# Norms whose roots are applied late, a token-major first norm, and attention in pairs of key groups, in a hybrid decoder layer

**Trace summary.** The page is one execution under the profiler, slowest core; times in us unless marked ns, Lnnn a source line. Parts: engine busy times, 40 slices in busy tenths (PEclk is TensorE's granted clock), DMA queues, the critical chain, the costliest instruction groups (busy, mean ns, idle before and its releaser), DMA issues.

```text
span 1313.7 us, 22572 instructions
## 1 busy us (share of the span) xinstructions
PE 1199.8 (91%) x9660; PEld 1043.3 (79%) x9660; DVE 575.9 (44%) x1037; ACT 388.5 (30%) x751; POOL 197.5 (15%) x271
## 2 busy tenths in 40 slices
PE   5899998977999998999999769899999999999696
PEld 4898888756545556768787569799999999999596
DVE  2667674542444554533323573632333332221542
ACT  3433453251223343202112311532232221111531
POOL 8786512600000001021004000000000000000000
PEclk8898999985556799967667979899999999999899
DMA  7333455402500001000000103222233332322021
GB/s 200 85 85 99 142 150 170 123 0 99 126 1 1 0 1 47 3 1 2 2 2 2 37 17 97 65 89 77 93 97 97 97 97 78 100 89 89 33 65 66
DMA packets 81112, 89.47 MB, mean 68 GB/s; under 512 B 12142, under 2 KB 75828, under 8 KB 79604
## 3 DMA queue, kind: packets, MB, share of 16 engines
q1 hardware_dynamic: 73792, 65.12, 16.5%
q0 software_dynamic: 5872, 16.49, 4.0%
q10 hardware_dynamic: 1348, 6.42, 1.3%
HBM read 78.72 MB, written 11.37 MB: 69 GB/s over the span
## 4 chain that ended last, share of the span: by engine, by line
PE 75%; DVE 13%; POOL 6%; issue 3%; ACT 2%; POOLq 1%; DMA 0%; DVEq 0%; ACTq 0%
PE psum L762 37%; PE psum L710 5%; PE psum L998 4%; PE psum L1040 4%; PE psum L795 3%; PE psum L1145 2%; PE psum L1152 2%; PE psum L889 1%; PE psum L1130 1%; PE psum L1036 1%; PE psum L1212 1%; POOL arena L533 1%; PE psum L1210 1%; PE psum L986 1%; PE psum L1010 1%
## 5 line engine op out<-in xcount | busy, mean ns | idle before, releaser
L762 PE MATMUL psum<-x_hi,w_hi 128*128 128x260 f32 x960 | 274.3, 286 | 12.4 <-DVE x_lo L1791 6.4
L762 PE MATMUL psum<-x_lo,w_hi 128*128 128x260 f32 x960 | 273.7, 285 | 0.0
L762 PE MATMUL psum<-x_hi,w_lo 128*128 128x260 f32 x960 | 272.6, 284 | 0.0
L762 PEld LDWEIGHTS psum<-x_hi,w_hi 128*128 128x128 f32 x960 | 182.4, 190 | 13.6 <-DVE x_lo L1791 6.9
L762 PEld LDWEIGHTS psum<-x_hi,w_lo 128*128 128x128 f32 x960 | 182.9, 190 | 0.0
L762 PEld LDWEIGHTS psum<-x_lo,w_hi 128*128 128x128 f32 x960 | 182.6, 190 | 0.1
L1784 DVE TENSOR_TENSOR w_lo<-ring,w_hi 128x2048 fp32r<-128x2048 f32 (+1 forms) x42 | 94.1, 2240 | 186.1 <-ACT w_hi L1337 186.1
L1337 ACT ACTIVATE w_hi<-ring 128x2048 fp32r<-128x2048 f32 (+1 forms) x42 | 78.4, 1868 | 119.1 <-PE psum L762 119.1
L710 PEld LDWEIGHTS psum<-ident,arena 128*128 128x128 f32 (+3 forms) x384 | 51.3, 166 | 73.5 <-issue 31.1
L710 PE MATMUL psum<-ident,arena 128*128 128x128 f32 (+3 forms) x384 | 77.7, 338 | 30.5 <-DMA arena<-in_x_sample 9.9
L762 PE MATMUL psum<-act_hi,w_hi 128*128 128x260 f32 x352 | 99.5, 283 | 0.0
(11 more groups left out here) (390 smaller groups left out, 2194.4 us busy)
## 6 DMA issues: line engine op xcount, KB each, us to landing
ring<-in_w_gate SPq DMA_DIRECT2D x11, 1024.0 KB, 5.2
ring<-in_w_up SPq DMA_DIRECT2D x11, 1024.0 KB, 5.4
ring<-in_w_down SPq DMA_DIRECT2D x8, 1024.0 KB, 4.9
ring<-in_w_in SPq DMA_DIRECT2D x14, 512.0 KB, 5.2
rwkv_factors<-arena ACTq DMA_DIRECT2D x4, 1024.0 KB, 7.1
ring<-in_cmp_w SPq DMA_DIRECT2D x4, 1024.0 KB, 6.1
arena<-rwkv_factors SPq DMA_DIRECT2D x4, 1024.0 KB, 8.4
ring<-in_w_ple_gate SPq DMA_DIRECT2D x4, 1024.0 KB, 4.9
```

Source lines behind the costliest of these rows:

```text
L762: mm(pss[h][:, 0:hi - lo], w[:, k, j * P:(j + 1) * P], x[:, k0 + k, lo:hi], start=(start and k == 0 and i == 0), stop=(stop and last))\
```

**Timings so far.**

- median of 3 runs: 1317.26 us
- profiled execution: 1315.34 us, span 1313.7 us
- TensorE busy: 1199.8 us (91%)
- DVE, ACT, POOL busy: 575.9, 388.5, 197.5 us
- mean granted TensorE clock: 0.877 of full speed
- DMA: 89.47 MB, 68 GB/s

**Task.**

```python
h = rmsnorm(x, norm_mix)                      # x * rsqrt(mean(x*x) + eps) * gain
q, kv, kw, gl, xr = split(h @ w_in)
o_nsa  = nsa_mixer(q, gl, kv, kw)             # attention, 8 heads, 2 key groups
o_rwkv, state, shift = rwkv_mixer(xr, ...)    # linear recurrence, 8 heads
x = x + concat([o_nsa, o_rwkv]) @ w_out
hf = rmsnorm(x, norm_ffn)
x = x + (silu(hf @ w_gate) * (hf @ w_up)) @ w_down
pg = sigmoid(rmsnorm(x, norm_ple) @ w_ple_gate)
x = x + pg * (p @ w_ple)
# nsa_mixer, for each head of 64 columns (group g holds heads g*4 .. g*4+3):
#   gate0 * softmax(q @ compressed_keys.T) @ compressed_values
# + gate1 * softmax(q @ selected_keys.T) @ selected_values     (causal)
# + gate2 * softmax(q @ window_keys.T)   @ window_values       (causal)
```

**Patch.**

**Load and first norm.** x arrives token-major, each tile of 128 tokens under its own semaphore, the single tokens first. ACT squares each tile with a running sum along the row and takes the root, DVE takes the reciprocal and scales the tile. The scaled tiles are transposed, the gain is applied on the way out of PSUM (ACT makes the high part, DVE the rest), and `first_chunk` goes through the first weight chunk with k outermost, 12 matmuls per k, the transposes of later k between them. The transposes of raw x come behind it; ACT copies them out. The parameters, the shift state and the first chunk (in four pieces) are loaded through SP's queue instead of ACT's. POOL clears a column of XR after its page gathers, behind a wait for xT.

**Attention.** 32 units (qt, r, v) hold both groups. Their scores stand side by side in two banks. The probabilities are not scaled: transposed, they become the stationary operand, and the moving operand is the values with a column of ones (`vaug`, 65 columns, made by POOL), so the sum comes out as column 65. DVE divides and multiplies by the gate when it adds the unit to `oq`, token-major (`out_unit`). The compressed values come once per block (`block_values`), and `mixed_turn` transposes the block's output. Scores run two units ahead.

**Norms before the FFN and before the last gate.** The product takes x times gain, without the root (`gained`, `rest_of_gained`). POOL sums the squares of the 8 tiles, one matmul with ones stands behind the first chunk (`summed_square`), and DVE multiplies each gate or up tile by the inverse root as it comes out of PSUM; Silu and Sigmoid run in place behind that. The last norm's p product stands directly behind p's transposes. w_out's input gets buffers of its own (o_hi, o_lo).

```diff
+            def first_chunk():
+
+                _, w1_, w2_ = split_parts(("xr", 0))
+                w1_, w2_ = (w.rearrange("p (k n) -> p k n", n=256) for w in (w1_, w2_))
+                groups = [f"xr{f}" for f in XR_PAIRS[0]]
+                pss = [[open_(f"{g}h{h}") for h in range(2)] for g in groups]
+                for k in range(KD):
+                    if k % 2 == 0:
+                        eng.wait_ge(*at(("first_lo", k // 2)))
+                    eng.wait_ge(*at("xnd_lo"))
+                    eng.wait_ge(*at(f"xnlo{k}"))
+                    for j, g in enumerate(groups):
+                        for h, (lo, hi) in enumerate(HALFS):
+                            for i, (w, x) in enumerate(((w1_, early_x_hi), (w2_, early_x_hi), (w1_, x_lo))):
+                                last = k == KD - 1 and i == 2
+                                names = [f"{g}h{h}"] if last else []
+                                if last and j == 1 and h == 1:
+                                    names.append(("used", ("xr", 0)))
+                                mm(pss[j][h][:, 0:hi - lo], w[:, k, j * P:(j + 1) * P], x[:, k, lo:hi], start=(k == 0 and i == 0), stop=last)\
+                                    .then_inc(pe.done, pe.tick(*names))
+                    if k < 4:
+                        bank_of[k + 4] = open_(f"xn{k + 4}")
+                        for t in range(QT):
+                            normal_turned(k + 4, t)
+
+            first_chunk()
             for k in range(KD):
                 ps = open_(f"x{k}")
...
+            def sum_of_squares(which):
+                pl.stage("ffn")
+                for k in range(KD):
+                    eng.wait_ge(*at(f"{which}sq{k}"))
+                    if k == 0:
+                        eng.tensor_copy(sqsum[:, :], sq[:, 0, :])\
+                            .then_inc(pl.done, pl.tick(f"{which}sum0"))
+                    else:
+                        eng.wait_ge(*pl.latest())
+                        eng.tensor_tensor(sqsum[:, :], sqsum[:, :], sq[:, k % 2, :], ALU.add)\
+                            .then_inc(pl.done, pl.tick(f"{which}sum{k}"))
+
...
+            def summed_square(which):
+
+                pe.stage("norm")
+                eng.wait_ge(*at(f"{which}sum{KD - 1}"))
+                for h, (lo, hi) in enumerate(HALFS):
+                    ps = open_(f"{which}ms{h}")
+                    mm(ps[:, 0:hi - lo], ones[:, :], sqsum[:, lo:hi], start=True, stop=True)\
+                        .then_inc(pe.done, pe.tick(f"{which}ms{h}"))
+                pe.stage("ffn")
+
...
+            units = [(qt, r, v) for qt in range(QT) for r in range(R) for v in range(2)]
             PER = len(units) // QT
-            AHEAD = 3
+            last_of = {"o": 7}
+
+            def open_out(name):
+                last_of["o"] = 13 - last_of["o"]
+                return open_(name, last_of["o"])

             def scores(i):
-                qt, r, g, v = units[i]
+                qt, r, v = units[i]
                 n = (qt + 1) * P
-                ps = open_(f"s{i}")
-                mm(ps[:, 0:n], qT[g * HD:(g + 1) * HD, r, qt * P:(qt + 1) * P], kT[g * HD:(g + 1) * HD, v, 0:n], start=True, stop=True)\
-                    .then_inc(pe.done, pe.tick(f"s{i}"))
+                for g in range(G):
+                    ps = open_(f"s{i}g{g}", 2 * (i % 2) + g)
+                    mm(ps[:, 0:n], qT[g * HD:(g + 1) * HD, r, qt * P:(qt + 1) * P], kT[g * HD:(g + 1) * HD, v, 0:n], start=True, stop=True)\
+                        .then_inc(pe.done, pe.tick(f"s{i}"))
...
+            def block_values(qt):
+                ps = open_out(f"ob{qt}")
+                for h2 in range(2):
+                    eng.wait_ge(*at(f"ptcs{qt}_{h2}"))
+                for r in range(R):
+                    for g in range(G):
+                        o = (r * G + g) * HD
+                        mm(ps[:, o:o + HD], ptcb[0:NCP, g * R + r, :], vcp[0:NCP, g * HD:(g + 1) * HD], start=True, stop=True)\
+                            .then_inc(pe.done, pe.tick(f"ob{qt}"))
+
...
             def values(i):
-                qt, r, g, v = units[i]
-                if i % PER == 0:
...
-                        .then_inc(pe.done, pe.tick(f"pv{i}", f"o{qt}"))
+                qt, r, v = units[i]
+                ps = open_out(f"o{i}")
+                for g in range(G):
+                    eng.wait_ge(*at(f"pts{i}g{g}"))
+                    for j in range(qt + 1):
+                        mm(ps[:, g * 65:(g + 1) * 65], ptb[:, 2 * (i % 2) + g, j * P:(j + 1) * P], vaug[:, j, v, g, :], start=(j == 0), stop=(j == qt))\
+                            .then_inc(pe.done, pe.tick(f"o{i}"))
...
+            block_values(0)
             for i in range(len(units)):
                 qt, u = divmod(i, PER)
-                if qt + 1 < QT and u == 8:
+                if qt + 1 < QT and u == 3:
                     block_scores(qt + 1)
-                if qt + 1 < QT and u == 12:
-                    block_turn(qt + 1)
-                if i + AHEAD < len(units):
-                    scores(i + AHEAD)
                 turned(i)
+                if i + 2 < len(units):
+                    scores(i + 2)
                 if i:
                     values(i - 1)
+                if qt + 1 < QT and u == 5:
+                    block_turn(qt + 1)
+                if qt + 1 < QT and u == 6:
+                    block_values(qt + 1)
+                if qt and u == 2:
+                    mixed_turn(qt - 1)
             values(len(units) - 1)
+            mixed_turn(QT - 1)
             pe.end("att")

```

```diff
...
+            def gained(which, gain, k):
+                eng.wait_ge(*at(f"{which}x{k}"))
+                eng.activation(x_hi[:, k, :], xT[:, k, :], ACT.Copy, scale=col(gain, k))
...
+                eng.activation(sq[:, k % 2, :], xT[:, k, :], ACT.Square)
...
+            def rest_of_gained(which, gain, k):
...
+                stt(out=x_lo[:, k, :], in0=xT[:, k, :], scalar=col(gain, k), in1=x_hi[:, k, :].bitcast(F32), op0=ALU.mult, op1=ALU.subtract)
...
+            def out_unit(i):
...
+                eng.reciprocal(of, ps[:, :, 64])
...
+                    stt(out=into, in0=ps[:, g, 0:HD], scalar=of[:, g:g + 1], in1=into, op0=ALU.mult, op1=ALU.add)
```

More of the change, by code:

```diff
@@ L204, in build @@
         kn_end = new.at
+        oq = Place(new.at - 2 * QT * P)(2 * T).rearrange("p (i r g d) -> p i r g d", i=2, r=R, g=G)
         dkn = new(256, NB)
@@ L1346, in hi_of_norm, with hi_of_input @@
                             .then_inc(ac.done, ac.tick(f"{which}hi{k}h{h}"))
-            def hi_of_input(which, ready, into=x_hi, tiles=range(KD)):
+            def hi_of_input(which, ready, into=o_hi, tiles=range(KD)):
                 for k in tiles:
@@ L1353, in hi_of_input @@
                         .then_inc(ac.done, ac.tick(f"{which}hi{k}"))
+            def gained(which, gain, k):
+                eng.wait_ge(*at(f"{which}x{k}"))
+                eng.activation(x_hi[:, k, :], xT[:, k, :], ACT.Copy, scale=col(gain, k))\
+                    .then_inc(ac.done, ac.tick(f"{which}hi{k}"))
+                if k >= 2:
+                    eng.wait_ge(*at(f"{which}sum{k - 2}"))
+                eng.activation(sq[:, k % 2, :], xT[:, k, :], ACT.Square)\
+                    .then_inc(ac.done, ac.tick(f"{which}sq{k}"))
@@ new lines, in root @@
+            def root(which):
+                for h, (lo, hi) in enumerate(HALFS):
+                    eng.wait_ge(*at(f"{which}ms{h}"))
+                    eng.activation(rstd[:, lo:hi], bank(f"{which}ms{h}")[:, 0:hi - lo], ACT.Sqrt, scale=1.0 / D, bias=eps[:, 0:1])\
+                        .then_inc(ac.done, ac.tick(f"{which}rt{h}", ("free", f"{which}ms{h}")))
+            eng.dma_start(xstage[0:NB, QT, :], a["x_sample"][:, 0, :])\
+                .then_inc(sem("load_xd"), ac.landed("load_xd", f"x_in{QT}"))
@@ new lines, in first_hi, with normal_hi @@
+            def first_hi(p):
+                eng.wait_ge(*at(("first", p)))
+                f, high, _ = split_parts(("xr", 0))
+                eng.activation(high[:, p * 512:(p + 1) * 512], f[:, p * 512:(p + 1) * 512], ACT.Copy)\
+                    .then_inc(ac.done, ac.tick(("first_hi", p)))
+            def normal_hi(k):
+                eng.wait_ge(*at(f"xn{k}"))
+                eng.activation(early_x_hi[:, k, 0:T], bank(f"xn{k}"), ACT.Copy, scale=col("norm_mix", k))\
+                    .then_inc(ac.done, ac.tick(f"xnhi{k}"))
@@ new lines, in _ @@
+            eng.wait_ge(*at("xnd_h"))
+            eng.activation(early_x_hi[:, :, T:NT], sq[:, 0, 0:KD * NB].rearrange("p (k b) -> p k b", k=KD), ACT.Copy)\
+                .then_inc(ac.done, ac.tick("xnd_hi"))
+            first_hi(0)
+            normal_hi(0)
+            normal_hi(1)
+            first_hi(1)
+            normal_hi(2)
+            normal_hi(3)
+            first_hi(2)
+            normal_hi(4)
+            normal_hi(5)
+            first_hi(3)
+            normal_hi(6)
+            normal_hi(7)
```

(26 more changed lines are left out.)

419 lines of the change are left out of this document (263 added, 156 removed).

**Forecast.** TensorE, busy 91%, was taken as the bound: passes times clock in attention, idle time in the load and before the FFN and last gate. −6.6 − 36 − 13.6 − 17 + 0.5 = −73 from 1315.3; forecast 1245 us, range 1200 to 1297.

**After the run.** Run time went down by 4.6%.

The changed kernel took 1281.99 us in the median of 4 runs (1251.95 to 1302.62), before 1317.62; the ratio is 0.954 with a 95% interval of 0.946 to 0.963, about 1257 us. Its executions, here and in the experiment after_again, fall into a lower group up to 1273 us and one at 1300 to 1304, and the ratio is taken over the lower ones, so that the plain median of four lies between the groups. The profiled execution took 1263.97 us, 51.4 us less than the one before.

What follows compares the result with a forecast made beforehand.

Steps and rivals of the forecast that it cites:

- The mechanism of attention: Attention: two groups' scores cost one, weights pace the value passes; stage 161 us against 197.5, gain 36.
- n = 1, 2 low and n = 4 high: Attention, n key blocks: clock at 1.2 GHz for n = 1, 2, half and half at 3, 2.4 GHz at 4.
- The norm before the FFN: After w_out: mean-square passes and idle time go as the root is multiplied in later; gain 13.6 us, bounds 5 and 14.
- rivals A to D: A: attention low, 1293 us (0.22); B: mostly high, 1199 (0.12); C: no overlap, 1276 (0.08); D: POOL's sums delay, 1271 (0.08).
- The load: Load and first norm: dense matmuls start earlier, POOL's gather chain stays where it is; gain 6.6 us, bounds 0 and 10.
- The last gate: Norm before the last gate: mean square and the p product's wait go; gain 17 us, bounds 8 and 19.
- Rival E: Slower: clock low through attention and then the recurrence, which loses 66 us; 1358 us, chance 0.05.

Runs made afterwards that it cites:

- after_again: The changed kernel run once more, unaltered: 1253.77 to 1303.89 us in 7 runs, with the longest execution traced.
- load_only: The kernel before with only the change's load and first norm: 1325.48 us, ratio 1.0042 (1.0020 to 1.0064).

**Why the prediction held, and where it did not.**

**What held.** The forecast was 1245 (1200 to 1297), and the lower executions lie at 1252 to 1273; the traced one gained 51 us of the 73 in the sum. The mechanism of attention came out as told, pair by pair: neighbours in 64-row halves cost one (shown by the scores apart), the columns do not set the pace of the value passes (shown by the wider ones; that the weights do is the reading left), and n = 1, 2 low and n = 4 high. The stage took 165.4 us, forecast 161. The norm before the FFN gave 14.9 for 13.6, and rivals A to D are out: attention is neither low to its end nor mostly high, the halves overlap, and POOL's sums hold up no chunk.

**What was luck.** That 161 and 165 lie so close is in part luck. Pairs at n = 1, 2 and 3 were about 0.2 us shorter than forecast, and n = 3, put at half and half, ran low for most of its pairs; the two errors go against each other. With the same attention the stage took 151 to 165 us in seven traces, as the clock rose earlier or later, which the forecast could not tell.

**The load failed.** "POOL's row of page gathers ... sets that chain, and the change leaves it where it is": the first half was right, the second wrong. I counted what the change takes from the path and not what it adds beside POOL. The bounds were 0 to 10, so a loss was not foreseen. Of the 7.8 us by which the last gather is late, 3.4 stand ahead of the first one; the scalings on ACT show that DVE's scalings make POOL's selects slower. The other 4.3 us are the two waits between gathers, which grew. Their cause is open: they grew further when the gathers began earlier (5.36 and 5.04 us, against 2.7 to 4.9 in the other traces with the new load), so something other than POOL's own pace lets the gathers through. In every trace with the row in one piece they stand in front of the 16th and the 31st DMA; with spread gathers the 16th waits too, 4.22 us, though it comes 12 us later. So the place goes by the number of DMAs and not by the time; no run tested why. Measured is a loss of 5 us instead of a gain of 6.6 (4.9 in the stage's trace, 5.5 by the ratio of load_only), and the spread gathers gave 11.6 us back. With TensorE's 12 us of waiting goes a low clock, from 64.3 to 81.4; in the trace with spread gathers, without the wait, the clock stays at 1.00 there.

**The last gate was mis-sized.** I took the end of the first chunk for the end of the matter: 17 us, measured 11.2. The sum left out what stands behind the root on DVE's queue: the low half of the second chunk, 5.91 us late. Moved ahead, the stretch gives 18.9 against before, so the step itself was right.

**The recurrence was taken as fixed.** Rival E had the place and the size (66 us; 46 were measured) with a chance of 0.05 for every execution; in 4 of the 11 timed executions of the changed kernel the time lies at 1300 or above, and the median of all 11 is 1269.4 us. E's reason was wrong: it let the recurrence start from attention's low clock, but the two traces with a long recurrence (after_again and the scalings on ACT) enter it at 1.00, and the first trace, with a short one, at 0.50. What the forecast missed is that such a cost can come in some executions only, so that a median over a few of them lies between two groups.

The prediction set a rule of the Trainium skill, "TensorE: Matmul & The Clock Gate", Part 4, against its rows. The Trainium skill says there that the high clock does not engage for transposes. No run here settles it: in the kernel before the clock rose twice right behind eight transposes, but the rises beside the 16 filler transposes come at the same places without them.

**What to carry to other kernels.**

Before crediting a stage with a shorter path, look for the slowest chain that feeds its end, here the gather issues on a helper engine, and ask what the change does beside it. When a reduction is moved behind the work it guarded, look at everything queued behind its last step on the same engine. In a stage with small matmuls the clock can be worth as much as the passes: here wider passes at the same pace came with a higher clock and 26 us, so they are worth a try where they cost no time. Time such kernels often, since the same program can meet a different clock in each execution. And before a rise of the clock is put down to what stands beside it, look where it comes in a trace without.

**What the runs showed of the hardware.**

- TensorE went without a gap through 37.0 us of small matmuls, most of them 64x32 and 64x64, at 0.50 in one execution (500.29 to 537.30); in another of the same program the same loop ran at 1.00 from 511.5 to 531. What decides between them is open.
- A pass with 128x128 weights takes 0.115 us with 65 columns and 0.118 with 130 at the high clock, and 0.22 with 8 or 65 columns at the low one.
- Four score passes of 64 rows and 512 columns take 1.13 us at the high clock with the two groups in different 64-row halves, as long as two passes of one group took before (1.12). One short wait between the groups cost 71 us over 32 pairs, in part because the clock was then lower.
- DVE's 128x1024 scalings from SBUF to SBUF and POOL's selects slow each other: six selects take 5.39 instead of 4.06 us, and one scaling 1.94 instead of 0.75. The Trainium skill, "SBUF — State Buffer", Terms, says that the two share a pair of ports which one of them holds for a whole instruction; the rows agree that they hinder each other, and do not show how.
- In a row of 32 DMAs from POOL the issue stood still in front of the 16th and the 31st in all ten traces with such a row, for 2.1 to 2.2 us with the old load and 2.7 to 5.4 with the new one. The cause is open.
